# A third pooling buffer, and the norm sums as two bf16 terms, in a two-layer hybrid decoder

### Which function is being tuned?

```python
for layer in range(2):
    h = rms_norm(x, norm_mix_g[layer])            # S = 2048 tokens, D = 1024
    q, k, v, u, gates = split(h @ w_in[layer])    # 512 | 512 | 512 | 512 | 2048
    y_a = moba_attention(q, k, v) @ w_branch_a[layer]
    # four groups of 128 channels, trailing mean over 2, 4, 8, 16 tokens, minus the token
    y_b = multiscale_pool(u, w_pool[layer], pool_scale[layer]) @ w_branch_b[layer]
    g = sigmoid(gates)
    x = x + (g[0] * y_a + g[1] * y_b) @ w_out[layer]
    h = rms_norm(x, norm_ffn_g[layer])
    x = x + conv_gated_mlp(h, ...)                # up 5632, causal conv of 3 taps, gated, down
return rms_norm(x, norm_final_g)

def rms_norm(x, g): return x * rsqrt(mean(x * x, -1) + 1e-6) * g
```

### What does the change do?

Three buffers `ub` in place of two. A copy into a buffer is put on the list only when the sums of the group three before it are reckoned to be done by then; before, it was enough that they had been put on the list. GpSimd sums seven rows of squares for the first three chunks and five for the last, and splits the fp32 sum into a bf16 high part and a bf16 rest; TensorE takes these two and the rows left over as bf16 matmuls. The statistic of a chunk is asked for after the fourth output tile of the next chunk (after the third in the last chunk) in place of the second, and VectorE's scaling of rows moves with it.

```diff
+SUMMED = (6, 6, 6, 4)
+STATS = (9, 3, 3, 2)
...
-            if kind == "Ou" and args[2] >= 2 and not {("Umix", args[2] - 2), ("Uhalo", args[2] - 1)} <= placed:
+            if kind == "Ou" and args[2] >= 3 and placed.get(("Umix", args[2] - 3), 1000000) > now + 40 * (only is not None):
                 continue
...
                 if kind[0] == "U":
-                    placed.add((kind, args[2]))
+                    placed[kind, args[2]] = now + (load[engine] + COST.get(kind, 0.0)) / STEP
...
-        ub = at("ub", [128, 2, 528], F32, offs["u"])
+        ub = at("ub", [128, 3, 528], F32, offs["u"])
...
+        parts = at("parts", [128, 2, 512], BF16, offs["tA"])
...
                 for c in range(NCH):
+                    last = SUMMED[c]
...
-                        if 2 <= kc <= 5:
+                        if 2 <= kc <= last:
                             pool.wait_ge("sq", n, c, kc)
                             pool.wait_ge("sum", n, c, kc - 1)
                             g.tensor_tensor(total[:, :], total[:, :], sq[:, c % 2, kc, :], ALU.add).then_inc(
                                 pool.sem, pool.mark("sum", n, c, kc))
+                        if kc == last:
+                            if c > 0:
+                                pool.wait_ge("stat", n, c - 1)
+                            pool.wait_ge("sum", n, c, last)
+                            g.tensor_copy(parts[:, 0, :], total[:, :]).then_inc(pool.sem, pool.mark("high", n, c))
+                            pool.wait_ge("high", n, c)
+                            g.tensor_tensor(parts[:, 1, :], total[:, :], parts[:, 0, :], ALU.subtract).then_inc(
+                                pool.sem, pool.mark("split", n, c))
...
-                    pe.wait_ge("pv")
-                    pe.wait_ge("sum", n, c, 5)
-                    t.matmul(bank(b), onesf, total[:, :], start=True, stop=False)
-                    for kc in (6, 7):
-                        pe.wait_ge("sq", n, c, kc)
-                        ins = t.matmul(bank(b), ones, sq[:, c % 2, kc, :], start=False, stop=(kc == 7))
+                    pe.wait_ge("split", n, c)
+                    for k in range(2):
+                        ins = t.matmul(bank(b), ones, parts[:, k, :], start=(k == 0), stop=(k == 1 and SUMMED[c] == 7))
+                    if SUMMED[c] < 7:
+                        for kc in range(SUMMED[c] + 1, 8):
+                            pe.wait_ge("sq", n, c, kc)
+                            ins = t.matmul(bank(b), ones, sq[:, c % 2, kc, :], start=False, stop=(kc == 7))
...
-                if m == 1 and c > 0:
+                if c > 0 and m == STATS[c]:
                     stat(n, c - 1)
...
-                        if u >= 2:
-                            dve.wait_ge("Umixed", l, u - 2)
-                            dve.wait_ge("Uhalo", l, u - 1)
-                        v.tensor_copy(ub[:, u % 2, 16:528], bank(b)).then_inc(dve.sem, dve.mark("u", l, g, c))
+                        if u >= 3:
+                            dve.wait_ge("Umixed", l, u - 3)
+                            dve.wait_ge("Uhalo", l, u - 2)
+                        v.tensor_copy(ub[:, u % 3, 16:528], bank(b)).then_inc(dve.sem, dve.mark("u", l, g, c))
...
-                        if 2 <= m <= 5 and c > 0:
-                            scale_rows(n, c - 1, 2 * m - 4, 2 * m - 2)
+                        if c > 0 and m > STATS[c]:
+                            k, n_left = m - STATS[c] - 1, 7 - STATS[c]
+                            scale_rows(n, c - 1, 8 * k // n_left, 8 * (k + 1) // n_left)
```

More of the change, by code:

```diff
@@ L123, in attention_order @@
     held = {}
-    placed = set()
+    placed = {}
     load = {"dve": 0.0, "pool": 0.0}
@@ L317, in program @@
         ones = cb[:, CB_ONE:CB_ONE + 128]
-        onesf = pv[:, PV_ONE:PV_ONE + 128]
         lt = cb[:, CB_LT:CB_LT + 64].rearrange("p (n m) -> p n m", n=8)
@@ L323, in program @@
         for name, n in (("pooled", 16384), ("attn", 16384), ("kz", 16384), ("qz", 8192), ("v", 8320),
-                        ("P", 8192), ("atok", 2048), ("u", 4224), ("tA", 2112), ("tB", 2112),
+                        ("P", 8192), ("atok", 2048), ("u", 6336), ("tA", 2112), ("tB", 2112),
                         ("t16", 64), ("gm", 256), ("cA", 1024), ("cE", 1024),
@@ L447, in sums @@
                             if c > 0:
-                                pool.wait_ge("stat", n, c - 1)
+                                pool.wait_ge("split", n, c - 1)
                             pool.wait_ge("sq", n, c, 1)
@@ L480, in pool_program @@
                         if c == 0:
-                            g.memset(ub[:, u % 2, 0:16], 0.0).then_inc(pool.sem, pool.mark("Uhalo", l, u))
+                            g.memset(ub[:, u % 3, 0:16], 0.0).then_inc(pool.sem, pool.mark("Uhalo", l, u))
                         else:
-                            g.tensor_copy(ub[:, u % 2, 0:16], ub[:, 1 - u % 2, 512:528]).then_inc(
+                            g.tensor_copy(ub[:, u % 3, 0:16], ub[:, (u - 1) % 3, 512:528]).then_inc(
                                 pool.sem, pool.mark("Uhalo", l, u))
@@ L486, in pool_program @@
                         m, c, u, j, d = item[1:]
-                        src = (ub[:, u % 2, :], tA, tB)[0 if j == 0 else 1 + (j - 1) % 2]
+                        src = (ub[:, u % 3, :], tA, tB)[0 if j == 0 else 1 + (j - 1) % 2]
                         dst = (tA, tB)[j % 2]
@@ L505, in pool_program @@
                         pool.wait_ge("mean", l, u)
-                        g.tensor_tensor(pooledT[:, m, chunk(c)], mean[:, 16:528], ub[:, u % 2, 16:528],
+                        g.tensor_tensor(pooledT[:, m, chunk(c)], mean[:, 16:528], ub[:, u % 3, 16:528],
                                         ALU.subtract).then_inc(pool.sem, pool.mark("Umix", l, m, c))
@@ L512, in pool_program @@
                             pool.wait_ge("t16", l, u)
-                            g.tensor_tensor(pooledT[:, m, 0:16], t16[:, :], ub[:, u % 2, 16:32], ALU.subtract).then_inc(
+                            g.tensor_tensor(pooledT[:, m, 0:16], t16[:, :], ub[:, u % 3, 16:32], ALU.subtract).then_inc(
                                 pool.sem, pool.mark("Umix", l, m, c))
@@ L904, in mixer @@
                             act.wait_ge("Uhalo", l, u - 1)
-                        a.activation(ub[:, u % 2, 16:528], bank(b), AF.Copy).then_inc(
+                        a.activation(ub[:, u % 3, 16:528], bank(b), AF.Copy).then_inc(
                             act.sem, act.mark("u", l, g, c))
```

### What does the profiler show before the change?

How to read it: one execution, slowest core, us unless ns; L and a number is a source line. 1 busy time by engine, 2 the same in 40 slices (tenths; PEclk the granted TensorE clock), 3 DMA queues, 4 the chain that set the end, 5 groups by cost and what they waited for, 6 DMA issues and landing times.

```text
span 1904.8 us, 30740 instructions; the slowest of 8 cores (1900.5 to 1904.8 us)
## 1 busy us (share of the span) xinstructions
PE 1840.5 (97%) x11456; PEld 908.9 (48%) x11456; DVE 1082.6 (57%) x1435; ACT 840.3 (44%) x1004; POOL 600.3 (32%) x594
## 2 busy tenths in 40 slices
PE   5999899999999999999999998999999999999997
PEld 2666544444444444444456664444444444444443
DVE  4655423335777467567774444333467764775767
ACT  5677662223444044034447776522244421431444
POOL 1033580103434034134422228401143421431443
PEclk9999999999999999999999999999999999999999
DMA  8302112221322222222041121122222222122114
GB/s 221 61 16 40 29 18 34 36 48 17 56 33 44 39 35 35 44 34 40 11 68 24 23 36 29 26 34 46 38 24 49 39 39 39 32 41 45 32 25 177
DMA packets 56065, 83.74 MB, mean 44 GB/s; under 512 B 21728, under 2 KB 25952, under 8 KB 55904
## 3 DMA queue, kind: packets, MB, share of 16 engines
q0 software_dynamic: 33760, 60.42, 20.5%
q1 hardware_dynamic: 22160, 21.35, 3.8%
HBM read 129.57 MB, written 8.39 MB: 72 GB/s over the span
## 4 chain that ended last, share of the span: by engine, by line
PE 88%; POOL 4%; DVE 2%; issue 2%; ACT 1%; DMA 1%; SPq 1%; DVEq 0%; POOLq 0%; ACTq 0%
PE ps L592 49%; PE ps L785 15%; PE ps L770 6%; PE ps L647 5%; PE ps L741 3%; PE ps L748 3%; PE ps L599 3%; PE ps L667 3%; DMA xs<-xt 1%; POOL pooledT L506 1%; POOL tA L496 1%; PE ps L583 1%; POOL tB L496 1%; DVE hs L982 1%; POOL tA L503 1%
## 5 line engine op out<-in xcount | busy, mean ns | idle before, releaser
L592 PE MATMUL ps<-hs,ring 128*128 128x512 bf16 x4608 | 1049.3, 381 | 21.6 <-DVE ub L1060 7.0
L592 PEld LDWEIGHTS ps<-hs,ring 128*128 128x128 bf16 x4608 | 447.5, 98 | 556.4 <-issue 36.8
L887 ACT ACTIVATE Pt<-ps 128x1024 bf16<-128x1024 f32 x320 | 278.9, 894 | 108.1 <-PE ps L647 61.5
L436 POOL TENSOR_TENSOR hid<-tg,tv 128x1024 bf16<-128x1024 f32 x82 | 193.1, 2355 | 363.0 <-DVE tv L1161 363.0
L785 PE MATMUL ps<-hid,ring 128*128 128x512 bf16 x1408 | 305.8, 379 | 0.1
L1161 DVE SCALAR_TENSOR_TENSOR tg<-ps,pv,tg 128x1024 f32<-128x1024 f32 (+2 forms) x176 | 225.7, 1283 | 97.3 <-ACT tg L950 87.7
L1161 DVE SCALAR_TENSOR_TENSOR tv<-ps,pv,tv 128x1024 f32<-128x1024 f32 (+2 forms) x176 | 225.7, 1282 | 69.9 <-ACT tv L950 60.7
L950 ACT ACTIVATE tg<-ps,pv 128x1024 f32<-128x1024 f32 x88 | 105.8, 1203 | 323.0 <-PE ps L592 323.0
L785 PEld LDWEIGHTS ps<-hid,ring 128*128 128x128 bf16 x1408 | 137.5, 98 | 166.7 <-issue 2.0
L950 ACT ACTIVATE tv<-ps,pv 128x1024 f32<-128x1024 f32 x88 | 105.9, 1204 | 189.1 <-PE ps L592 189.1
L647 PE MATMUL ps<-qz,kz 72*128 72x512 bf16 (+3 forms) x640 | 177.7, 347 | 5.7 <-ACT Pt L887 4.5
(11 more groups left out here) (86 smaller groups left out, 1491.9 us busy)
## 6 DMA issues: line engine op xcount, KB each, us to landing
ring<-w_up POOLq DMA_DIRECT2D x88, 256.0 KB, 3.7
ring<-w_in POOLq DMA_DIRECT2D x64, 256.0 KB, 4.5
xs<-xt SPq DMA_DIRECT2D x16, 512.0 KB, 17.3
yt<-yst SPq DMA_DIRECT2D x16, 512.0 KB, 2.7
ring<-w_down POOLq DMA_DIRECT2D x32, 224.0 KB, 3.8
ring<-w_ab POOLq DMA_DIRECT2D x16, 256.0 KB, 5.6
ring<-w_out POOLq DMA_DIRECT2D x16, 256.0 KB, 4.9
ring<-w_down POOLq DMA_DIRECT2D x16, 256.0 KB, 4.0
```

The lines of the kernel that those rows point to most:

```text
L436: g.tensor_tensor(hid[:, i - FPASS[p][0], hf * 1024:(hf + 1) * 1024], tg[:, hf, :], tv[:, hf, :], ALU.mult).then_inc(pool.sem, pool.mark(" ...
L592: ins = t.matmul(bank(b), w[:, kc, :], hs[:, c, kc, :], start=(kc == 0), stop=(kc == 7))
L887: a.activation(Pt[:, pi, 0:w], ps[:, sl * 1024:sl * 1024 + w], AF.Exp, scale=0.125).then_inc(act.sem, act.mark("E", l, s))
```

### How long did it take before?

| | before |
|---|---|
| median of three runs | 1905.35 us |
| the profiled execution's own time | 1905.87 us |
| its span (slowest core) | 1904.8 us |
| TensorE matmuls busy | 1840.5 us, 97% |
| VectorE busy | 1082.6 us, 57% |
| ScalarE busy | 840.3 us, 44% |
| GpSimd busy | 600.3 us, 32% |

### Faster or slower?

Run time stayed within half a per cent, down by 0.32%.

The changed kernel takes 1899.6 us (median of eight runs, 1898.57 to 1900.66) against 1905.4 us before: a ratio of 0.9968, interval 0.9957 to 0.998, so some 6 us faster, where 18 were forecast. One of the eight executions of the kernel before took 2151 us; such slow executions, in which the cores of a die show a lower clock, enter neither the 1905.4 nor the ratios. The profiled execution has a span of 1897.5 us.

What follows compares the result with a forecast made beforehand. The prediction took TensorE to bound the kernel: 1905.4 us less 8.6 for the norm statistics and 10 for the third buffer gives about 1887 us, range 1879 to 1896.

Steps and rivals of the forecast that it cites:

- The statistics: Norms inside the out projection and last down projection: fewer TensorE slots per statistic, 40 x 0.216 = 8.6 us less.
- GpSimd's extra operations: In the norm statistics: two more operations per chunk, expected to add no wait beyond a few tenths at the very end.
- The third buffer: End of attention, where pooling groups come close together: takes away about 10 us of TensorE's 17.8 us idle time.
- the burst: Pooling groups at the end of attention: the only place where GpSimd is the limit, 36 of 40 us busy.
- The price that was named for the other side: Attention: later copies hold PSUM banks longer, TensorE stalls some 6 us more per layer, ending near 1909 us; slower 0.02.

### Why the gain was a third of what was forecast

**The statistics were sized right.** The forecast was that one norm statistic would fall from six matmul slots of 0.216 us to three, and to five in the last chunk, 8.6 us in all on a TensorE that never idles there. A statistic of three slots measured 0.65 us after the change against 1.30 before, and the stages that hold the norms became 8.1 us shorter. GpSimd's extra operations for each chunk (a cast of 0.61 and a subtraction of 1.16 us, and in three of four chunks one more addition, which the forecast left out) stayed out of the way: TensorE waits 1.0 us for the sums over the whole kernel, and waited 1.2 us before.

**The third buffer gave nothing, and this is the step that failed.** The forecast put about 10 us on it, with the argument that GpSimd "is not the limit over the whole phase, only in the burst", so that one more buffer would free VectorE's queue and with it TensorE. With the third buffer and its rule alone the kernel took 1909.1 us, 3.7 more than before. The main cause of the missing gain: the gates begin with a matmul on the sums of the thirteenth of sixteen pooling groups, and GpSimd, which does all these sums one after the other, needs 58.5 us without a gap over 0.2 us from the fifth group's copy to those sums, with two buffers and with three. The 36 busy us of 40 that the forecast took for a burst are a piece of this run, and the other 4 are pauses of up to 0.16 us between one operation and the next. A buffer lets copies come sooner to an engine that is already full; it does not make its run shorter. In the kernel before, TensorE's waits inside attention filled just the time that GpSimd needed: in the first layer TensorE ended attention at 269.2 us, and the sums were done at 268.7. After the change it ended attention earlier, at 262.7 us, and then stood for 5.1 us until GpSimd was done at 267.7; in the second layer it stood as long (on three of the sixteen stands of eight cores and two layers it was 3.5 us). From 225 to 280 us of the first layer TensorE idled 8.8 us before and 10.5 after.

**Both ends of that cause were moved on the chip.** With GpSimd's multiplication by one over the window length left out, its run fell from 58.5 to 44.0 us, TensorE's stand and VectorE's waits for a buffer went, and the kernel took 1879.9 us, 19.7 less than the changed one. With GpSimd's work as it was, but the waiting matmul set behind two gate projections of the same chunk, TensorE had work for nearly all of the stand and the kernel took 1889.7 us, 10 less. The same late place with two buffers and the new statistics gave 1899.7 us, nothing against the changed kernel's 1899.6: there the idle time is still inside attention, out of its reach. So the third buffer did collect TensorE's idle time in one place, where it could be used, but the change did not use it.

**Why the buffer alone made it slower.** The stand costs the clock too. Behind the 5.1 us without a matmul the granted clock was a mean of 0.77 of the full one from 268 to 274 us, between the two levels of 1.2 and 2.4 GHz: two matmuls took 1.01 us where they took 0.59. The gates took 172.1 and 172.2 us after the change, 170.3 and 170.4 before, and 170.3 again when GpSimd's run was short; that is 1.8 us in each layer. On the slowest core 1.4 of them lie between the first gate matmul and the first one on the attention output (6.86 us after, 5.44 before). The Trainium skill's page "TensorE: Matmul & The Clock Gate", section "What's actually happening", says that the array falls back to half clock when it has been idle; the granted clock of 0.77 behind the stand agrees. The kernel before had lost clock as well: behind a wait of 4.5 us inside attention the granted clock was 0.84 over ten us and 0.96 over forty. (The page's forty slices, which show only tenths and put everything from 0.9 up under one digit, do not show this.) But there GpSimd's run went on beside it, and the gates could not begin earlier in any case.

**The price that was named for the other side** (banks held longer, projections pushed together, 6 us more of stalls in each layer) did not come in that form: from 225 to 260 us TensorE idled 4.2 of 35 us, where it was 6.5 before. The loss sat behind attention.

What stays open: with the buffer half alone attention and gates lost some 2.8 us by the stages, in the full change 1.5. A further 1.3 us lie in the last feed-forward of that execution, where the clock fell on seven of eight cores behind a wait of 2.17 us that the kernel before has too (there on one core); why on so many is not shown. The third buffer and the new rule for its copies were not run apart from each other, nor were the new statistics alone. That VectorE could take over some of the sums was not tried.

### What carries over to other kernels?

Before adding a buffer between two engines, follow the consumer's run from its first piece to the piece that the next stage asks for: if it has no gaps, the buffer only moves the wait, and what helps is a shorter run, or a next stage that asks for that piece last. An engine at 32% of the span can set the end of a stage; here it showed in the trace of the kernel before, as operations back to back for 58 us that end half a microsecond before the next stage begins. If an idle time can't be removed, put independent matmuls into it: here the stand of 5.1 us also slowed the matmuls behind it, to a granted clock of 0.77 over six us.

### What did the runs show of the hardware?

On GpSimd the one-input multiplication of a 128x512 fp32 tile took 1.57 us, longer than the two-input addition of 527 columns (1.08 us). These lines group the changed kernel's GpSimd work (count, busy us, mean ns, idle before):

```profile
L507 POOL TENSOR_TENSOR tA<-ub 128x527 f32<-128x527 f32 x32 | 34.4, 1075 | 4.7 <-POOL ub L494 0.2
...
L514 POOL TENSOR_SCALAR tB<-tA 128x512 f32<-128x512 f32 x16 | 25.2, 1572 | 2.3 <-POOL tA L507 2.3
...
L464 POOL CAST parts<-total 128x512 bf16<-128x512 f32 x16 | 9.7, 609 | 2.1
```

So the multiplication that divides by the window length was the dearest single operation of a group. Leaving it out gave just its own time: nine groups in the run, 1.6 us each, and the run shrank by 14.5 us. The Trainium skill's "GPSIMD Engine Reference", section "4.1 Engine selection", gives two-input element work on GpSimd as about twice as slow as on VectorE and one-input work as near line rate. VectorE's addition of 512 fp32 columns, with one operand in PSUM, took 0.69 us here; GpSimd's addition of 527 columns in SBUF takes 1.6 times that, somewhat less than the page's two. VectorE's copy of 512 fp32 columns out of PSUM also took 0.69 us: GpSimd's cast at 0.61 us is no slower, as the second part has it, but the 1.57 us of the multiplication do not fit it.
